# Between two blocks: sixteen turned blocks of h spread among the first products, the second quarter scaled in one go, and identity transposes on TensorE

**Trace summary.** How to read it: one execution, slowest core, us unless ns; L and a number is a source line. 1 busy time by engine, 2 the same in 40 slices (tenths; PEclk the granted TensorE clock), 3 DMA queues, 4 the chain that set the end, 5 groups by cost and what they waited for, 6 DMA issues and landing times.

```text
span 2190.9 us, 27655 instructions
## 1 busy us (share of the span) xinstructions
PE 2144.7 (98%) x9998; PEld 1699.1 (78%) x9998; DVE 1282.7 (59%) x2112; ACT 780.2 (36%) x1023; POOL 88.9 (4%) x130
## 2 busy tenths in 40 slices
PE   7999999999999999999999999989999999999999
PEld 5887877778787778777788888768877778776787
DVE  5567767677777767678752323262237777566333
ACT  5232424323242423334441212352234446554211
POOL 0000000000000000000000000000000001100000
PEclk9999999999999999999999999999999999999999
DMA  6555556555555655555463423433332322012332
GB/s 214 168 152 164 175 153 177 151 146 168 167 164 158 177 151 164 159 156 181 157 226 106 154 96 132 143 103 105 96 88 67 101 75 87 34 58 67 126 115 96
DMA packets 213856, 294.44 MB, mean 134 GB/s; under 512 B 16074, under 2 KB 150114, under 8 KB 212642
## 3 DMA queue, kind: packets, MB, share of 16 engines
q1 hardware_dynamic: 200722, 256.12, 38.1%
q0 software_dynamic: 8624, 29.04, 4.8%
q10 hardware_dynamic: 4448, 8.45, 1.1%
HBM read 273.51 MB, written 20.05 MB: 134 GB/s over the span
## 4 chain that ended last, share of the span: by engine, by line
PE 95%; DVE 2%; ACT 1%; DMA 1%; issue 1%; ACTq 0%; POOL 0%; DVEq 0%; SPq 0%; POOLq 0%
PE ps L2220 28%; PE ps L2221 28%; PE ps L2222 28%; PE ps L2308 2%; PE ps L2312 1%; PE ps L2549 1%; PE ps L2547 1%; PE ps L2569 1%; PE ps L2460 1%; PE ps L2290 1%; PE ps L2550 1%; PE ps L2560 0%; PE ps L2385 0%; PE ps L2292 0%; DMA vrows<-in_kv_a_norm_dram 0%
## 5 line engine op out<-in xcount | busy, mean ns | idle before, releaser
L2220 PE MATMUL ps<-hn_hi,w_hi 128*128 128x512 f32 x1280 | 517.8, 405 | 0.1
L2221 PE MATMUL ps<-hn_lo,w_hi 128*128 128x512 f32 x1280 | 505.6, 395 | 0.0
L2222 PE MATMUL ps<-hn_hi,w_lo 128*128 128x512 f32 x1280 | 505.5, 395 | 0.0
L1658 DVE TENSOR_TENSOR w_lo<-w_raw,w_hi 128x1024 fp32r<-128x1024 f32 x174 | 213.4, 1229 | 426.6 <-ACT w_hi L1047 425.1
L1047 ACT ACTIVATE w_hi<-w_raw 128x1024 fp32r<-128x1024 f32 x174 | 183.8, 1060 | 486.7 <-PE ps L2222 446.3
L1407 DVE TENSOR_TENSOR w_lo<-w_raw,w_hi 128x1024 fp32r<-128x1024 f32 x162 | 198.2, 1224 | 227.7 <-ACT w_hi L920 227.2
L920 ACT ACTIVATE w_hi<-w_raw 128x1024 fp32r<-128x1024 f32 x162 | 171.3, 1058 | 432.3 <-PE ps L2222 413.4
L2220 PEld LDWEIGHTS ps<-hn_hi,w_hi 128*128 128x128 f32 x1280 | 240.1, 188 | 62.6 <-DVE w_lo L1407 3.4
L2221 PEld LDWEIGHTS ps<-hn_lo,w_hi 128*128 128x128 f32 x1280 | 240.2, 188 | 60.7 <-issue 5.0
L2222 PEld LDWEIGHTS ps<-hn_hi,w_lo 128*128 128x128 f32 x1280 | 239.9, 187 | 58.8
L2220 PE MATMUL ps<-w_hi,y_hi 128*128 128x512 f32 x512 | 205.7, 402 | 7.5 <-DVE y_lo L1667 7.5
(11 more groups left out here) (366 smaller groups left out, 2690.3 us busy)
## 6 DMA issues: line engine op xcount, KB each, us to landing
ada_raw<-in_w_ada_dram SPq DMA_DIRECT2D x128, 384.0 KB, 3.4
w_raw<-in_ssm_w_in_dram SPq DMA_DIRECT2D x96, 512.0 KB, 4.6
w_raw<-in_ssm_w_in_dram SPq DMA_DIRECT2D x128, 256.0 KB, 4.2
w_raw<-in_w_in_dram SPq DMA_DIRECT2D x64, 512.0 KB, 3.9
w_raw<-in_ssm_w_out_dram SPq DMA_DIRECT2D x60, 512.0 KB, 3.9
csb<-cs_rows POOLq DMA_DIRECT2D x32, 512.0 KB, 6.8
w_raw<-in_w_out_dram SPq DMA_DIRECT2D x32, 512.0 KB, 3.9
y_rows<-yt POOLq DMA_DIRECT2D x8, 1024.0 KB, 4.7
```

The costliest lines, as they stand in the source:

```text
L1658: nc.vector.tensor_tensor(w_lo[:, slot, :], w_raw[:, slot, :], w_hi[:, slot, :].bitcast(F32), ALU.subtract).then_inc(lo_ready, 1)
L2220: nc.tensor.matmul(out_, a_hi, b_hi, start=start, stop=False)
L2221: nc.tensor.matmul(out_, a_hi, b_lo, start=False, stop=False)
L2222: return nc.tensor.matmul(out_, a_lo, b_hi, start=False, stop=stop)
```

**Starting point.**

- median of 3 runs: 2194.42 us (2192.72 to 2194.52)
- profiled execution: 2192.71 us, span 2190.9 us
- TensorE (PE) busy in the span: 2144.7 us (98%)
- VectorE (DVE) busy: 1282.7 us (59%)
- ScalarE (ACT) busy: 780.2 us (36%)
- mean granted clock of TensorE: 0.992 of full
- chain that ended last: PE 95%, DVE 2%, ACT 1%, DMA 1%

**Computes.**

```python
def first_block(x, ...):
    hn = rmsnorm(x, ln_g[0])
    x = x + ssm_mixer(hn, ...)             # ends in y @ ssm_w_out
    return rmsnorm(x, final_g)

def second_block(x, c, ...):
    mod = silu(c) @ w_ada[l] + b_ada[l]
    shift, scale, gate = jnp.split(mod, 3, axis=-1)
    h = rms_norm(x) * (1.0 + scale[:, None, :]) + shift[:, None, :]
    proj = h @ w_in[l]
    ...
    return x + gate[:, None, :] * y
```

**Change tried.** On TensorE only four blocks are turned ahead of unit 0. Each later block is turned behind the three products of a block four before it, in the first half of units 0 to 2, and the wait for `h_lo` is now for each block rather than for a unit. On VectorE all four tiles of the second quarter are scaled right behind the first quarter, and the later quarters follow between the `h_lo` blocks as before, one quarter earlier; the scale columns are formed after the root has been asked for. TensorE transposes the identity into bank 6, unread: eight times among the sums of the scale columns, and twelve times behind them. ScalarE's loop is written out as two functions with the same order of `h_mod` and `h_hi`, and the two weight splits come behind the `h_hi` of blocks 3 and 7.

```diff
@@ ScalarE @@
+            modulate(0)
+            make_h_hi(0)
+            modulate(1)
+            for kb in range(1, KB):
+                if kb + 1 < KB:
+                    modulate(kb + 1)
+                make_h_hi(kb)
+                if kb in (3, 7):
+                    u = (kb + 1) // UKT + 1
                     split_hi(U_RNN + u, u, landed_before(U_RNN) + 1)
@@ VectorE @@
-            ada_cols(1)
             dve.wait_ge(x1g_squared, NT * OUT_PANELS)
             st.done(nc.vector.tensor_tensor(x1gs, x1gs, x1_part[:, 1, :], ALU.add))
             st.wait()
             nc.vector.scalar_tensor_tensor(x1rr, x1gs, 1.0 / D, x1rr, ALU.mult, ALU.add).then_inc(root_asked, 1)
+            ada_cols(1)
             dve.wait_ge(root_done, NT + 2)
...
             for t in range(2):
                 scale_x1(0, t)
+            for t in range(NT):
+                scale_x1(1, t)
             for kb in range(KB):
...
-                if kb < KB - 4:
-                    scale_x1(kb // 4 + 1, kb % 4)
+                if kb < KB - 8:
+                    scale_x1(kb // 4 + 2, kb % 4)
@@ TensorE @@
                                           start=True, stop=True)
+                    if k and b % 2:
+                        keep_running(1)
                 mm.then_inc(ada_reduced, 1)
+
+            def keep_running(turns):
+
+                for _ in range(turns):
+                    nc.tensor.transpose(ps[:, 6, 0:P], ident[:], ident[:])
...
             ada_piece(1)
+            keep_running(12)
...
             def first_panel(u):
                 pe.wait_ge(lo_ready, U_RNN + u + 1)
-                pe.wait_ge(h_lo_ready, (u + 1) * UKT)
                 for n in range(2):
...
                     for k in range(UKT):
                         kb = u * UKT + k
+                        if n == 0:
+                            pe.wait_ge(h_lo_ready, kb + 1)
                         w = [unit_ap(r, u)[:, k, n * P:(n + 1) * P] for r in (w_hi, w_lo)]
                         mm = three(ps[:, n, :], *w, h_hi[:, kb, :], h_lo[:, kb, :], kb == 0, kb == KB - 1)
+                        if n == 0 and kb + UKT < KB:
+                            turn_x1(kb + UKT)
...
-            for kb in range(KB):
+            for kb in range(UKT):
                 turn_x1(kb)
-                if kb in (7, 11):
-                    first_panel(kb // 4 - 1)
-            first_panel(2)
-            first_panel(3)
+            for u in range(UPP):
+                first_panel(u)
```

More of the change, by code:

```diff
@@ L1128, in _, with modulate, make_h_hi @@
             act.wait_ge(ada_cols_ready, 2)
[L1129 to L1141, removed]
+            def modulate(kb):
+                act.wait_ge(h_turned, kb + 1)
+                if kb >= 4:
+                    act.wait_ge(h_lo_ready, kb - 3)
+                nc.scalar.activation(h_mod[:, kb % 4, :], ps[:, 4 + kb % 4, :], ACT.Identity,
+                                     bias=shc[:, kb:kb + 1], scale=scc[:, kb:kb + 1]).then_inc(h_mod_ready, 1)
+            def make_h_hi(kb):
+                act.wait_ge(h_mod_ready, kb + 1)
+                nc.scalar.activation(h_hi[:, kb, :], h_mod[:, kb % 4, :], ACT.Copy).then_inc(h_hi_ready, 1)
+            modulate(0)
[7 more added lines that the diff above has]
+                    u = (kb + 1) // UKT + 1
                     split_hi(U_RNN + u, u, landed_before(U_RNN) + 1)
```

**Outcome.** Change in run time: -0.4%.

The changed kernel took 2183.79 us (median of 6 runs, 2182.86 to 2188.66) against 2193.88 us before (6 runs, 2192.14 to 2194.52). The ratio is 0.996 (the medians alone give 0.9954), with a 95% interval of 0.9948 to 0.9973, so the gain is 10.1 us by the medians and between about 6 and 11 us by the interval. The forecast was 2186.5 us.

A forecast was written before the change was run, and what follows sets the result against it. TensorE (PE) was taken to bound the kernel: first product at about 1423.9 plus 28.3 us ends at 1452.2 against 1461.13, gaining 8.9 us, less about 1 us stutter, leaving 8; forecast 2186.5 us, range 2183.2 to 2190.8.

The forecast's parts named there:

- TensorE holds the end there, so what it gets back moves the end: Between last output product and gate sums: time TensorE loses or regains moves the program's end by as much.
- The waits for the second quarter and the two or three waits of 1.33 us go: TensorE before the gate sums: the 3.18 us wait for VectorE's scaling and two or three 1.33 us waits disappear.
- The first real turn comes about 6.5 us after the start of the column sums, a little late: TensorE's first block turn comes no earlier than before, at 1421.1, despite asking for the root first.
- The seven transposes among the sums: Identity transposes ahead of the end of TensorE's column sums, claimed to add about 0.9 us before the first turn.
- A block's low part is ready 2.80 us after its turn begins: From turn to low part: 2.80 us, read from 1446.66 to 1449.46; the first product then starts at about 1423.9.
- From the first product on, 96 products, twelve turns and about 1 us of stutter: TensorE up to the gate sums: products of 0.234 us, turns of 0.49 us, 28.3 us, plus about 1 us stutter.
- The identity transposes are worth the clock: TensorE's unread transposes around the column sums: they remove no wait themselves; their worth is keeping the clock up.
- The forecast's other price: If the clock falls and stays at half through the first unit, about 5 us are lost, time near 2191.
- The size of the whole, 8 us: Whole kernel: 8.9 us gained before the gate sums, less about 1 us of stutter, leaving 8.

**Why the forecast of the gain held, and which of its steps did not.**

The kernel took 2183.79 us after and 2193.88 us before. The main cause is shown: TensorE no longer waits in the stretch between the last output product and the gate sums. The stretch fell from 46.52 to 38.73 us, by 7.79 us, and TensorE's waits in it from 8.79 to 1.49 us, by 7.30 us. Identity transposes fill part of the time instead, but with these left out the waits were still only 1.81 us and the stretch 39.07 us. Scaling the second quarter at once, alone in the old order, took 3.33 us off the stretch (1.93 us of waits, the rest by more of the work at full clock); the rest of the change without it took 4.50 us off (46.52 to 42.02). That the two add up to 7.83 is in part chance, since the clock fell at other places in each of these traces.

1. *TensorE holds the end there, so what it gets back moves the end.* Right. From the gate sums to the end of the program the two traces take 729.8 us each, so all 7.79 us arrived. Executions differ there too: with the four traces of the experiments it is 728.1 to 732.9 us.

2. *The waits for the second quarter and the two or three waits of 1.33 us go.* Right. TensorE stood 3.18 us for the quarter; with the second quarter alone scaled at once 0.50 us of waiting was left in that place and 1.12 us had come behind it. With the new order but the quarter still scaled late, TensorE stood 2.42 us for it again, since the turn of the fifth block comes in its queue ahead of the second block's products. There were two waits of 1.33 us, and both are gone. They had been read as standing between the turned blocks and the unit that needs them; they stood ahead of the fourth turn of a group, which needs the bank that the low part of the block four before it frees.

3. *The first real turn comes about 6.5 us after the start of the column sums, a little late.* It came at 6.57 us, but by luck. The seven transposes among the sums were put at 0.9 us and took 0.43 us (sums of 3.63 us before, 4.06 us after). ScalarE had scaled its tiles of the first quarter by 1418.63 us (two tiles from 1417.29, 1.34 us), 5.74 us after the start. What held the turn up was the transposes behind the sums, for which the forecast had no term: TensorE was turning the identity, at half clock, up to 1419.46.

4. *A block's low part is ready 2.80 us after its turn begins, so the first product starts 9.3 us after the column sums.* Too short. The step took 3.47 us (1419.46 to 1422.93), so the first product came at 10.04 us. About 0.4 us of the difference is the clock, as the first turns still ran at half: with the second quarter late the clock was whole there, and the step took 3.04 us (1423.11 to 1426.15). The 2.80 us had also been read across two blocks, from the turn of one to the low part of the one before it, because ScalarE's old loop formed `h_hi` of a block behind `h_mod` of the next. The description of the change calls that order the same; for the first block it is not, as `make_h_hi(0)` stands ahead of `modulate(1)`. That makes the first low part start 0.52 us sooner than with the old loop and the same transposes, and the second 0.15 us later:

```profile
1422.09 0.69 DVE L1804 TENSOR_TENSOR h_lo<-h_mod,h_hi 128x512 fp32r<-128x512 f32 x1 [1.94 <-ACT h_hi L1139]
1423.95 0.69 DVE L1804 TENSOR_TENSOR h_lo<-h_mod,h_hi 128x512 fp32r<-128x512 f32 x1 [0.77 <-ACT h_hi L1139]
```

```profile
1422.61 0.69 DVE L1794 TENSOR_TENSOR h_lo<-h_mod,h_hi 128x512 fp32r<-128x512 f32 x1 [4.05 <-ACT h_hi L1138]
...
1423.80 0.69 DVE L1794 TENSOR_TENSOR h_lo<-h_mod,h_hi 128x512 fp32r<-128x512 f32 x1
```

The first two rows are of the changed kernel, the others of the old order with the identity transposes alone; the first real turn began within 0.01 us of the same time in both. What this order is worth to the stretch no run shows.

5. *From the first product on, 96 products, twelve turns and about 1 us of stutter, 29.3 us together.* It took 28.69 us, and 0.40 us of waiting was left of the stutter. The shortfall of 0.6 us nearly makes good the delay of step 4: the whole stretch had been put at 38.6 us and took 38.73. That this sum came out so close is luck, as two misses cancel.

6. *The identity transposes are worth the clock.* This is the step that failed. Without them TensorE had half the clock for about 10 us of the stretch, against 3.4 us with them, and the stretch took 39.07 us instead of 38.73; the kernel's time was 2182.49 us (2180.68 to 2188.69), not above the changed kernel's. Put into the old kernel, with the later scale columns but without the new order, they changed nothing: 46.55 us, and a time of 1.0003 of before (0.9994 to 1.0012). They bring the clock back sooner, but take about as much: they held up the first turn, whose data was there 0.83 us earlier. It does not follow that half a clock is cheap. In the changed kernel itself the 3.4 us of it cost about 1.1 us: with the second quarter late, the same TensorE instructions up to the first product ran at the whole clock, and it came at 8.92 us instead of 10.04. As single traces differ by that much, 0.34 us cannot be told from nothing. The forecast's other price, about 5 us for half a clock through the whole first unit, was not met in any run; the nearest is the run with the second quarter late, where 3.4 us at half clock inside that unit cost about 1.6 us.

7. *The size of the whole, 8 us.* The stretch gave 7.79. The medians differ by 10.1, since executions also differ ahead of that stretch: it began between 1411.89 and 1417.23 us in six traces with the same code before it, the later the more time at half clock lay ahead of it (6.8 to 17.0 us). In the pair compared here it began 1.72 us earlier after the change, and that goes with 3.4 us at half clock near 1030 us that the trace before had and the trace after had not. Against 29 further runs of the kernel before (median 2192.65 us) the difference is 8.9 us. So about 8 of the 10 us are the change's; how much of the rest is chance in the few runs stays open.

**What to carry to other kernels.**

Where one engine's queue holds work for two chains, put each step right behind the work that can hide its wait, and look at what it stands ahead of: a turn waiting for late data cost 2.42 us although the products behind it were ready. Cost a stretch at half clock by the work in it that something else waits for: 3.4 us of it cost about 1.6 us here where TensorE had products to do, and about 1.1 us ahead of the first product. Filler work has a price of its own when the real work becomes ready behind it: the first turn stood 0.83 us behind identity transposes here, and with and without them the stretch took 38.73 and 39.07 us. A gain of a few microseconds is better read from the stretch in the trace than from medians that scatter by as much, but one trace of a stretch also carries an execution's clock, about 1 us here.

**What the runs showed of the hardware.**

In the changed kernel the clock fell to half while TensorE was busy without a gap (4.00 of 4.00 us from 1412.8 on), in the run of one-column sums and identity transposes (mean 0.53 from 1416.8 to 1420.4), and came back at about 1420.4 although TensorE had done nothing but transposes since 1416.95. In another kernel with the same TensorE instructions up to there, the one with the second quarter late, the clock stayed whole from the column sums to the first product (1.00 from 1417.2 to 1426.1). So the same work kept the clock in one execution and lost it in another. The Trainium skill, in "TensorE: Matmul & The Clock Gate", section "Part 4: PE-mode transpose", says that the full clock does not engage for transposes, which it says do not count as busy in the same way; by that rule the clock would have come back only with the products, from 1422.93 on. The trace disagrees: it was back 2.5 us earlier.
